# Unsplit pooling and gate units, an earlier copy of the half-layer sum, and quartered last units

**Trace summary.** The page is one execution under the profiler, slowest core; times in us unless marked ns, Lnnn a source line. Parts: engine busy times, 40 slices in busy tenths (PEclk is TensorE's granted clock), DMA queues, the critical chain, the costliest instruction groups (busy, mean ns, idle before and its releaser), DMA issues.

```text
span 613.7 us, 6639 instructions; the slowest of 8 cores (608.4 to 613.7 us)
## 1 busy us (share of the span) xinstructions
PE 589.6 (96%) x2588; PEld 372.7 (61%) x2588; DVE 493.8 (80%) x432; ACT 433.4 (71%) x363; POOL 47.0 (8%) x55
## 2 busy tenths in 40 slices
PE   6999999999899989999999999999999999999994
PEld 6888656776666655556656566556554555555552
DVE  1998899988898788888878879879777668777785
ACT  3963889877996667878678778677666666656674
POOL 1101100010100000003013012022000000000000
PEclk9899999999999999999999999999999989999997
DMA  8999851755999997999999999999999999999991
GB/s 237 339 313 333 267 156 69 281 146 182 300 292 337 321 343 252 331 345 346 344 347 316 342 347 348 331 348 327 337 345 339 345 345 315 340 347 345 344 313 45
DMA packets 29776, 184.16 MB, mean 300 GB/s; under 512 B 3343, under 2 KB 3647, under 8 KB 10544
## 3 DMA queue, kind: packets, MB, share of 16 engines
q1 hardware_dynamic: 28632, 181.24, 87.6%
q0 software_dynamic: 736, 1.54, 1.3%
q10 hardware_dynamic: 376, 0.95, 0.7%
HBM read 182.94 MB, written 0.78 MB: 299 GB/s over the span
## 4 chain that ended last, share of the span: by engine, by line
PE 77%; DMA 17%; DVE 2%; ACT 2%; issue 1%; POOL 0%; ACTq 0%; DVEq 0%
PE ps L504 17%; PE ps L501 16%; PE ps L499 16%; DMA raw<-w_down 13%; PE ps L577 9%; PE ps L563 6%; PE ps L541 4%; PE ps L547 2%; PE ps L589 2%; DMA raw<-x_cols 2%; DVE raw_lo L938 1%; DMA windows<-windows 1%; ACT w_hi L731 1%; PE ps L656 1%; PE ps L530 1%
## 5 line engine op out<-in xcount | busy, mean ns | idle before, releaser
L938 DVE TENSOR_TENSOR raw_lo<-raw,w_hi 128x2048 fp32r<-128x2048 f32 x162 | 371.9, 2311 | 84.5 <-ACT w_hi L731 84.4
L731 ACT ACTIVATE w_hi<-raw 128x2048 fp32r<-128x2048 f32 x162 | 308.9, 1916 | 131.3 <-PE ps L504 58.9
L504 PE MATMUL ps<-raw_lo,f_hi 128*68 128x512 f32 x244 | 68.0, 401 | 2.6 <-DVE raw_lo L938 2.3
L499 PE MATMUL ps<-w_hi,x_hi 128*68 128x512 f32 x256 | 70.4, 397 | 0.0
L501 PE MATMUL ps<-w_hi,x_lo 128*68 128x512 f32 x256 | 70.0, 395 | 0.0
L504 PE MATMUL ps<-raw_lo,x_hi 128*68 128x512 f32 x256 | 69.3, 392 | 0.0
L499 PE MATMUL ps<-w_hi,f_hi 128*68 128x512 f32 x244 | 67.1, 397 | 0.2
L501 PE MATMUL ps<-w_hi,f_lo 128*68 128x512 f32 x244 | 67.0, 397 | 0.0
L504 PEld LDWEIGHTS ps<-raw_lo,f_hi 128*68 128x68 f32 x244 | 32.4, 139 | 31.2 <-DVE raw_lo L938 12.2
L501 PEld LDWEIGHTS ps<-w_hi,x_lo 128*68 128x68 f32 x256 | 35.7, 139 | 24.1 <-issue 0.8
L504 PEld LDWEIGHTS ps<-raw_lo,x_hi 128*68 128x68 f32 x256 | 35.3, 138 | 23.8
(11 more groups left out here) (184 smaller groups left out, 605.9 us busy)
## 6 DMA issues: line engine op xcount, KB each, us to landing
raw<-w_up SPq DMA_DIRECT2D x64, 1024.0 KB, 12.8
raw<-w_down SPq DMA_DIRECT2D x61, 1024.0 KB, 26.6
raw<-w_in SPq DMA_DIRECT2D x16, 1024.0 KB, 7.6
raw<-w_out SPq DMA_DIRECT2D x16, 1024.0 KB, 7.3
raw<-w_ux SPq DMA_DIRECT2D x5, 1024.0 KB, 16.1
raw<-w_first SPq DMA_DIRECT2D x4, 768.0 KB, 14.1
raw<-x_cols SPq DMA_DIRECT2D x3, 1024.0 KB, 18.8
raw<-w_down SPq DMA_DIRECT2D x12, 256.0 KB, 19.5
```

The costliest lines, as they stand in the source:

```text
L499: pe.matmul(ps[0:rows, bank + c, :], high, wh[:, c * BANK:(c + 1) * BANK], start=first, stop=False)
L504: mm = pe.matmul(ps[0:rows, bank + c, :], high, wl[:, c * BANK:(c + 1) * BANK], start=False, stop=last)
L731: act.activation(split_of(w)[0], raw_of(w), ACT.Copy).then_inc(hi_ready, 1)
L938: dve.tensor_tensor(low, raw_of(w), high.bitcast(F32), ALU.subtract).then_inc(lo_ready, 1)
```

**Timings so far.**

- time, median of 3 runs: 617.01 us
- profiled execution: time, span of the slowest core: 615.5 us, 613.7 us
- spans of the 8 cores: 608.4 to 613.7 us
- TensorE busy: 589.6 us (96%)
- VectorE busy, ScalarE busy: 493.8 us (80%), 433.4 us (71%)
- split of one unit: ScalarE, VectorE: 1916 ns, 2311 ns on average
- weights stream: 184.16 MB moved, mean 300 GB/s
- DMA share, 60 to 100 us; 100 to 120 us; 180 to 200 us: 0.62; 0.55; 1.00
- DMA share, 220 to 240 us; 240 to 560 us: 0.81; 1.00
- granted clock, 220 to 240 us; 240 to 560 us: 0.91; 0.99

**Task.**

```python
h = rmsnorm(x, norm_mix_g)
u_x, u_gate, u_pool = split(h @ w_in)            # 1024 columns each
xc = causal_conv(u_x)                            # width 4
y_lru = rg_lru(xc) * gelu(u_gate)                # gated linear recurrence
y_pool = pool_mix(u_pool) @ w_pool * scale       # windows 2, 4, 8, 16
x = x + concat(y_lru, y_pool) @ w_out            # the sum of the first half
h2 = rmsnorm(x, norm_mlp_g)
f = relu(h2 @ w_up)
x = x + (f * f) @ w_down
y = rmsnorm(x, norm_final_g)
```

**Modification.** Four units (`po` 2 and 3, `ga` 2 and 3) are no longer split: TensorE multiplies the raw fp32 weights by a plain fp32 copy of the 80 kept columns, which ScalarE makes in the opening. In the last unit of `w_out` each bank reports when it is done; VectorE copies two banks, ScalarE the other two, and the transposes go in four groups, one ahead of each of the first four units of `w_up`. The last eight units are split and multiplied in quarters; of these only the last three are also loaded in quarters, as before. The identity matrix is placed and loaded elsewhere, two memsets are shorter, some positions in the stream move by one, and the two parts of the output store change order.

```diff
-WHOLE = [INDEX["wp", 0]]
+WHOLE_PAIRS = (2, 3)
+OWN_K = [2 * n + i for n in WHOLE_PAIRS for i in range(2)]
+WHOLE = [INDEX["wp", 0]] + [INDEX[kind, n] for kind in ("po", "ga") for n in WHOLE_PAIRS]
...
-IN_PARTS = 3
+IN_PARTS = 8
+LOADED_IN_PARTS = 3
...
-GATES_AFTER = [6, 7, 8, 9, 13, 15, 18, 21]
-DECAY_AFTER = [6, 7, 8, 9, 13, 15, 18, 21]
+GATES_AFTER = [6, 6, 8, 9, 13, 15, 18, 21]
+DECAY_AFTER = [6, 6, 8, 9, 13, 15, 18, 21]
...
-POOL_ROWS_AFTER = 19
+POOL_ROWS_AFTER = 20
...
-TURN_GATE_AT = 26
-GELU_AFTER = 29
+TURN_GATE_AT = 27
+GELU_AFTER = 30
...
+            eng.dma_start(d["y_rows"][whole:T, cols], f_rows[whole:T, cols]).then_inc(y_stored, 16)
             eng.dma_start(d["y_rows"][0:whole, cols], f_rows[0:whole, cols]).then_inc(y_stored, 16)
-            eng.dma_start(d["y_rows"][whole:T, cols], f_rows[whole:T, cols]).then_inc(y_stored, 16)
...
                     mm = pe.matmul(ps[0:rows, bank + c, :], high, wl[:, c * BANK:(c + 1) * BANK], start=False, stop=last)
+                    if w == OUT_END and c < 3:
+                        mm.then_inc(out_bank_done, 1)
...
+            def project_whole(w, n, bank):
+                whole = raw_of(w).rearrange("p (i e) -> p i e", i=2)
+                pe.wait_ge(*landed(LOAD_OF["w", w]))
+                pe.wait_ge(x_own_ready, len(OWN_K))
+                for i in range(2):
+                    k = 2 * n + i
+                    for c in range(2):
+                        mm = pe.matmul(ps[0:GROWS, bank + c, :], x_own[:, OWN_K.index(k), :], whole[:, i, c * BANK:(c + 1) * BANK],
+                                       start=(k == 0), stop=(k == KC - 1))
+                mm.then_inc(unit_used, 1)
...
+            def turn_x2(g):
+                if g == 0:
+                    pe.wait_ge(gate_copied, 1)
+                if g < 2:
+                    pe.wait_ge(x2_ready, g + 1)
+                else:
+                    pe.wait_ge(x2_by_scalar, g - 1)
+                for i in range(4):
+                    k = 4 * g + i
+                    mm = pe.transpose(ps[:, 4 + g, i * T:(i + 1) * T], x2[0:T, k * P:(k + 1) * P], ident[0:T, 0:T])
+                mm.then_inc(x2_t, 1)
...
-                    project(w, n, 4 if kind == "ga" else 6)
+                    (project_whole if w in WHOLE else project)(w, n, 4 if kind == "ga" else 6)
...
-                    if w == OUT_END:
-                        turn_x2()
                 elif kind == "up":
                     blk, k = divmod(n, KC)
+                    if blk == 0 and k < 4:
+                        turn_x2(k)
                     if blk == 0:
                         pe.wait_ge(x2_lo_ready, k + 1)
...
+                    if (blk, k) == (0, 0):
+                        pe.wait_ge(x2_ready, 2)
+                        pe.wait_ge(x2_by_scalar, 2)
...
+            def keep_x2():                           # ScalarE, at X2_AFTER
+                act.wait_ge(*used(OUT_END))
+                for c in (2, 3):
+                    act.activation(x2[0:T, c * BANK:(c + 1) * BANK], ps[0:T, c, :], ACT.Copy).then_inc(x2_by_scalar, 1)
...
+            def keep_own(r):                         # ScalarE, in the opening
+                for k in OWN_K:
+                    if k // X_PER == r:
+                        at = k % X_PER * COLS
+                        act.activation(x_own[:, OWN_K.index(k), :], raw_slot(LOAD_OF["x", r])[:, at + HALO_AT:at + COLS], ACT.Copy,
+                                       scale=column("g_mix", k)).then_inc(x_own_ready, 1)
...
             for w in range(PARTED_FROM, LAST + 1):
-                act.wait_ge(*used(w - SLOTS))
+                freed = w - SLOTS
+                if freed < PARTED_FROM:
+                    act.wait_ge(*used(freed))
+                if w <= LAST - LOADED_IN_PARTS:
+                    act.wait_ge(*landed(LOAD_OF["w", w]))
                 for c in range(LAST_PARTS):
-                    act.wait_ge(last_in[w - PARTED_FROM][c], 16)
+                    if freed >= PARTED_FROM:
+                        act.wait_ge(last_used, LAST_PARTS * (freed - PARTED_FROM) + c + 1)
+                    if w > LAST - LOADED_IN_PARTS:
+                        act.wait_ge(last_in[LAST - w][c], 16)
                     act.activation(bank_part(split_of(w)[0], c), bank_part(raw_of(w), c), ACT.Copy).then_inc(last_hi, 1)
...
+            def keep_x2():                           # VectorE, at X2_AFTER - 1
+                for c in range(2):
+                    dve.wait_ge(out_bank_done, c + 1)
+                    dve.tensor_copy(x2[0:T, c * BANK:(c + 1) * BANK], ps[0:T, c, :]).then_inc(x2_ready, 1)
```

More of the change, by code:

```diff
@@ L197, in build @@
         after = place("one_row", [P, T], F32, after)
+        assert after <= x_lo_at + 15 * 4 * COLS
+        place("ident", [P, P], F32, x_lo_at + 15 * 4 * COLS)
         assert after <= x_end
@@ L205, in build @@
         place("ext", [P, EXT])
+        spare = 4 * (FLAGGED * CELL) - (4 * (LEAD + COLS + 1) + 31) // 32 * 32
         place("mult", [P, FLAGGED * CELL])
+        at[0] -= spare
         place("decay", [P, FLAGGED * CELL])
+        at[0] -= spare
         lru_end = at[0]
@@ L221, in build @@
         place("vec", [P, VECTORS])
-        place("ident", [P, P])
+        place("x_own", [P, len(OWN_K), GROWS])
         place("ones", [P, P], F32, at[0])
@@ L250, in build @@
         one_row = b["one_row"]
-        conv_base, from_old = b["conv_base"], b["from_old"]
+        conv_base, from_old, x_own = b["conv_base"], b["from_old"], b["x_own"]
         lru_c, half_bias, tiny, row_col, halo_norm = b["lru_c"], b["half_bias"], b["tiny"], b["row_col"], b["halo_norm"]
@@ L274, in build @@
         eps_set = sem("eps_set")
+        x_own_ready = sem("x_own_ready")
         ones_set, pads_set, log_ready, exp_ready, col_rstd_ready, spread, rstd_ready = (
@@ L290, in build @@
             sem("lasts_ready"), sem("pooled_ready"), sem("y_hi_ready"), sem("y_lo_ready"))
+        out_bank_done, x2_by_scalar = sem("out_bank_done"), sem("x2_by_scalar")
         x2_ready, x2_t, x2_hi_ready, x2_lo_ready = sem("x2_ready"), sem("x2_t"), sem("x2_hi_ready"), sem("x2_lo_ready")
@@ L297, in build @@
             sem("x3_squared"), sem("mean3_ready"), sem("root3_ready"), sem("r3_ready"))
-        last_in = [[sem(f"last_in{i}_{c}") for c in range(LAST_PARTS)] for i in range(IN_PARTS)]
+        last_in = [[sem(f"last_in{i}_{c}") for c in range(LAST_PARTS)] for i in range(LOADED_IN_PARTS)]
         one_set, g_row_in, g_spread, g_kept = sem("one_set"), sem("g_row_in"), sem("g_spread"), sem("g_kept")
@@ L412, in load @@
                         dst = dst.rearrange("p (i e) -> p i e", i=2)
-                    if LOADS[r][1] >= PARTED_FROM:
+                    if LOADS[r][1] > LAST - LOADED_IN_PARTS:
                         for c in range(LAST_PARTS):
-                            sp.dma_start(bank_part(dst, c), bank_part(src, c)).then_inc(last_in[LOADS[r][1] - PARTED_FROM][c], 16)
+                            sp.dma_start(bank_part(dst, c), bank_part(src, c)).then_inc(last_in[LAST - LOADS[r][1]][c], 16)
                     else:
@@ L425, in _ @@
             for r in range(LOAD_OF["w", TOGETHER], len(LOADS)):
-                if LOADS[r] == ("w", 10):
+                if LOADS[r] == ("w", UX[-1] + RAW + 1):
+                    sp.wait_ge(*used(UX[-1]))
                     sp.dma_start(ident[:], d["ident"]).then_inc(ident_in, 16)
@@ L440, in _ @@
             pool.memset(b["eps"][:], EPS).then_inc(eps_set, 1)
-            pool.memset(b["mult"][:], 0.0).then_inc(pads_set, 1)
-            pool.memset(b["decay"][:], 0.0).then_inc(pads_set, 1)
+            pool.memset(b["mult"][:, 0:LEAD + COLS + 1], 0.0).then_inc(pads_set, 1)
+            pool.memset(b["decay"][:, 0:LEAD + COLS + 1], 0.0).then_inc(pads_set, 1)
             pool.wait_ge(vec_in, 16)
@@ L782, in y_pool_high, with x2_high @@
                                    scale=column("pool_scale", m)).then_inc(y_hi_ready, 1)
[L784 to L787, removed]
+            def x2_high(g):
+                act.wait_ge(x2_t, g + 1)
+                for i in range(4):
+                    k = 4 * g + i
+                    act.activation(x2_hi[:, k, :], ps[:, 4 + g, i * T:(i + 1) * T], ACT.Copy,
                                    scale=column("g_mlp", k)).then_inc(x2_hi_ready, 1)
+            def keep_x2():
+                act.wait_ge(*used(OUT_END))
+                for c in (2, 3):
+                    act.activation(x2[0:T, c * BANK:(c + 1) * BANK], ps[0:T, c, :], ACT.Copy).then_inc(x2_by_scalar, 1)
             def second_norm():
-                act.wait_ge(x2_ready, 4)
+                act.wait_ge(x2_ready, 2)
+                act.wait_ge(x2_by_scalar, 2)
                 act.activation(f_rows[0:T, :], x2[0:T, :], ACT.Square, accum_out=sumsq).then_inc(sumsq_ready, 1)
@@ L831, in x_high @@
                                scale=column("g_mix", k)).then_inc(x_hi_ready, 1)
+            def keep_own(r):
```

(26 more changed lines are left out.)

**Effect.** Run time went down by 1.2%.

The kernel takes 609.49 us after the change (median of 4 runs, 608.77 to 610.82), against 617.12 us before in the same comparison (616.29 to 617.71). The ratio is 0.9877, with a 95% interval of 0.986 to 0.9893, so the change saves about 7.6 us. The profiled execution took 609.69 us.

What follows compares the result with a forecast made beforehand. The prediction took TensorE to bound the kernel, busy for 589.6 of 613.7 us. Front 0.5, sum 2 and end 1.6 us made 4.1 us, so 612.9 us, in a range of 610.0 to 616.4.

Steps and rivals of the forecast that it cites:

- the front: Unsplit pooling and gate units before the sum: about 0.5 us gained, or one lost if new copies delay the opening.
- Plain fp32 adds 2.8 us of passes: At the four unsplit units: 3.44 us each on TensorE against 2.73 split, about 2.8 us added.
- Relieving ScalarE and VectorE removes most of the 2.8 us of idle time around the gate product: Beside pooling units two and three: TensorE idles 1.32 and 1.45 us; most of 2.8 us was expected to go.
- the wait for the window transfer: Before the turn of the pooling rows: gate unit three fills part of the wait for the 8.43 us transfer.
- The change at the sum is worth 2 us: At the first half's sum: early copies and one transpose group start the first product sooner; 2 us counted.
- The quarters are worth 1.6 us, the reordered store nothing: Near the end: products start after about 0.6 us, not 1.92, with less subtraction lag; 1.6 us, store about nothing.
- The extra copies could delay the opening: In the opening: copies add 1 us, part of the slower case at 618.8 us; chance of slower 0.07.
- Gains ahead of the stream are kept, although the transfers run without a gap behind it: Before about 180 us and around 230: TensorE time saved also brings forward transfers held by the ring of raw buffers.

Runs made afterwards that it cites:

- the front alone: Pooling and gate units 2 and 3 unsplit in plain fp32, with moved positions and memory, against the kernel before; 619.33 us, ratio 0.9942.

**Why the time fell by 7.6 us and not by 4.1.**

The kernel takes 609.49 us; 612.9 was forecast. The main cause of the gain is that TensorE stops waiting in the front and at the sum, and that the weight transfers, held back by the ring of buffers, come forward with it. Made alone, the unsplit units take 0.58% off (3.6 us), the change at the sum (earlier copies, transposes in groups) 0.53% (3.3 us), and the quarters with the reordered store 0.22% (1.4 us). The direction was forecast rightly; the time lay below the stated range of 610.0 to 616.4 us, and the term that failed is the front.

- *Plain fp32 adds 2.8 us of passes.* Right: two unsplit units take 6.87 us and one takes 3.45, against 2.73 for a split one. The Trainium skill, on the page FP8 and Floating Point Precision, section TensorE Precision Notes, counts four passes through the array for true fp32; the trace agrees, with 0.86 us for a plain product against 0.23 for one fp32r pass.
- *Relieving ScalarE and VectorE removes most of the 2.8 us of idle time around the gate product.* Right, and all of it went: with the pooling units alone unsplit, TensorE has no gap there, and the time falls by 0.27% (1.7 us). The moved place of the second head's gates does not do it alone: with it and the gate units unsplit, the idle times stay at 1.33 and 1.45 us. The two engines are not idler there, though: on core 6, from 80 to 94 us, VectorE is busy for 13.0 us before and after, ScalarE for 12.3 and 13.0.
- *The front gains about 0.5 us.* This is the step that failed: it gains 3.7 us, by the mean of the eight cores. TensorE's idle time between the fourth unit and the turn of the pooling rows falls by 4.0 us (4.44 to 0.42), against 2.8 us of added passes, and the stretch behind the turn is 1.2 us shorter (5.78 to 4.58), because the clock no longer falls there. That makes 2.4. Of the other 1.3 us, 1.1 lie in instructions beside the waits, by their starts in the traces: two split units behind a gate product take 5.89 us where nothing waits, and took 6.33 and 6.35 us before at the two waits; the gate product between the idle times took 1.96 us, and the one ahead of plain units takes 1.71. The forecast had the wait for the window transfer only partly filled, and it did not have the clock at all. Before, five of the eight cores fell to 1.2 GHz behind that wait, which cost four of them 1.6 us and one 3.2 (from the turn to the pool matrix 6.2 and 7.8 us, against 4.6); the slowest core, from which the forecast was read, was among the other three. With every unit split and only the window matrices transferred earlier, the wait fell from 1.50 to 0.31 us, no core lost its clock, and the front was 1.9 us shorter (unchanged, it takes 148.9 to 149.9 us in three traces).
- The Trainium skill, on the page TensorE: Matmul & The Clock Gate, section HAM oscillation — how this bites in real kernels, describes a matmul loop whose waits for transfers, of about 3 to 5 us, leave the next group of matmuls at the throttled clock. The trace agrees in part: the granted clock was 0.74 to 0.87 in the 13 us around this wait on five cores before and 1.00 on all eight after, but waits of 1.0 to 2.0 us were enough here, and three cores kept their clock behind waits of 1.15 to 1.93 us.
- *The change at the sum is worth 2 us.* Near enough on TensorE's own path: 1.9 us in the two traces. Made alone it measured 3.3 us, with an interval of 1.7 to 4.8; whether the transfers, whose share in 218 to 236 us rose from 0.76 to 0.97 on the eight cores to 0.99 to 1.01, add to TensorE's own gain is not settled.
- *The quarters are worth 1.6 us, the reordered store nothing.* Right: 1.4 us for both together, made alone (0.4 to 2.4).
- *The extra copies could delay the opening.* The opening grew by 0.27 us on average, far less than it differs between cores (45.2 to 50.4 us before).
- *Gains ahead of the stream are kept, although the transfers run without a gap behind it.* Right: on the median core the transfers reach 60 MB 3.2 us sooner than before, 100 MB 6.3 and 180 MB 7.5. The stretch from the sixth unit of `w_up` to the turn of the last block took 177.3 us before and 177.5 after, and the three parts made alone add up to 8.3 us, against 7.6 together, which their intervals do not tell apart.

**What to carry to other kernels.**

A wait of TensorE can cost more than its length, here 1.6 us more on four cores of eight and 3.2 on one: add the passes that run at the low clock behind it, and read that clock on every core before summing up, since the slowest core may be one on which it did not fall. When a helper engine is nearly full just where TensorE waits, giving TensorE more passes and the helper fewer can pay: here 2.8 us of extra passes bought 3.7 us net. Behind this ring of buffers, time that TensorE gained ahead of a saturated stream was kept, because the transfers came forward with it.

**What the runs showed of the hardware.**

The length of the wait alone does not decide whether the clock falls. With split gate units and waits of 1.0 to 2.7 us ahead of the turn of the pooling rows, it fell on 27 of 32 cores (the kernel before, and the kernels with the change at the sum alone, at the end alone and of the pooling units alone), and one of those on which it did not fall had waited 1.93 us. With plain fp32 gate units ahead of the turn it fell on none of 24 cores (the kernel after, the front alone, the gate units alone), though six of them had waited 0.94 to 1.25 us; with all units split, the window matrices transferred early and waits of up to 0.83 us, on none of 8. Whether the plain passes themselves keep the clock up was not tried.

The same transfer of the window matrices took a median of 8.1 us (eight cores) when it was issued near 150 us, behind the transfer of the old pooling rows, and 5.0 us when it was issued ahead of that transfer, near 140 us.
